# Expert weights split in six half pieces of 1024 columns instead of three pieces of 2048

## The edit

Each piece is handled as two halves of 1024 columns. `WH2` and `WL2` are views of the same `WH` and `WL` with six slots. ScalarE rounds a piece in two instructions, VectorE subtracts in two, TensorE waits for and gives back each half by itself, and the counts of `low_ready`, `high_ready` and `piece_used` double. The loads stay 1 MB each and are still released by the whole piece. In `down` the loops over `k` and over the two halves of the output columns change places, so that a half piece (one `k`) is used up at a time.

```diff
@@ -102,6 +102,8 @@
 SPOS = {p: n for n, p in enumerate(STREAM)}
 NRAW = 7
 NSPLIT = 3
+HALF = PIECE // 2
+NHALF = 2 * NPC
 assert NPC % NRAW == 0 and NPC % NSPLIT == 0
 
 
@@ -351,6 +353,7 @@
         early.close()
         WH = sb("WH", [P, NSPLIT, PIECE], F32R)
         WL = sb("WL", [P, NSPLIT, PIECE], F32R)
+        WH2, WL2 = (t[:, :, :].rearrange("p n (s f) -> p (n s) f", s=2) for t in (WH, WL))
         dense = ExitStack()
 
         def sbd(name, shape, dt=F32):
@@ -604,7 +607,7 @@
                     return
                 if q == SPOS[(2, 0, 0)] - 1:
                     q += 1
-                sp.wait_ge(low_ready, p * (NE * NPC) + e * NPC + q - NRAW + 1)
+                sp.wait_ge(low_ready, p * (NE * NHALF) + e * NHALF + 2 * (q - NRAW + 1))
 
             for q in range(NRAW):
 
@@ -1168,22 +1171,23 @@
                         def at(per, n):
                             return p * (NE * per) + e * per + n
 
-                        def piece(kind, j, half):
-
-                            q = SPOS[(kind, j, half)]
-                            pe.wait_ge(low_ready, at(NPC, q + 1))
-                            n = DM if kind == 2 else COLS
-                            return [t[:, q % NSPLIT, :].rearrange("p (c n) -> p c n", n=n) for t in (WH, WL)]
+                        def half_piece(kind, j, half, part):
+
+                            n = 2 * SPOS[(kind, j, half)] + part
+                            pe.wait_ge(low_ready, at(NHALF, n + 1))
+                            w = DM if kind == 2 else COLS
+                            return [t[:, n % (2 * NSPLIT), :].rearrange("p (c n) -> p c n", n=w) for t in (WH2, WL2)]
 
                         def up(kind, j):
 
                             for half in range(2):
-                                wh, wl = piece(kind, j, half)
                                 for i in range(4):
                                     c = 4 * half + i
+                                    if i % 2 == 0:
+                                        wh, wl = half_piece(kind, j, half, i // 2)
                                     ins = three(psum[2 * (j % 2) + kind][:, :], HGH[:, c, :], HGL[:, c, :],
-                                                wh[:, i, :], wl[:, i, :], c == 0, c == KC - 1)
-                                    if i == 3:
+                                                wh[:, i % 2, :], wl[:, i % 2, :], c == 0, c == KC - 1)
+                                    if i % 2:
                                         ins.then_inc(piece_used, 1)
                                     if j == 1 and kind == 0 and c % 2:
                                         scatter(at, c - 1)
@@ -1206,16 +1210,16 @@
 
                             pe.wait_ge(turned, at(EB, j + 1))
                             for i in parts:
-                                wh, wl = piece(2, j, i)
-                                for half in range(2):
-                                    if j == 0 and i == 0:
-                                        pe.wait_ge(y_copied, at(2, 1 + half))
-                                    for k in range(2):
+                                for k in range(2):
+                                    wh, wl = half_piece(2, j, i, k)
+                                    for half in range(2):
+                                        if j == 0 and i == 0 and k == 0:
+                                            pe.wait_ge(y_copied, at(2, 1 + half))
                                         cols = slice(half * 512, (half + 1) * 512)
-                                        ins = three(psum[4 + half][:, :], ATH[:, j % 2, 2 * i + k, :], ATL[:, j % 2, 2 * i + k, :],
-                                                    wh[:, k, cols], wl[:, k, cols], j == 0 and i == 0 and k == 0,
-                                                    j == EB - 1 and i == 1 and k == 1)
-                                ins.then_inc(piece_used, 1)
+                                        ins = three(psum[4 + half][:, :], ATH[:, j % 2, 2 * i + k, :],
+                                                    ATL[:, j % 2, 2 * i + k, :], wh[:, 0, cols], wl[:, 0, cols],
+                                                    j == 0 and i == 0 and k == 0, j == EB - 1 and i == 1 and k == 1)
+                                    ins.then_inc(piece_used, 1)
 
                         for j in range(EB):
                             if j == 0:
@@ -1512,7 +1516,7 @@
 
                     def copy_sum(at):
 
-                        act.wait_ge(piece_used, at(NPC, NSPLIT))
+                        act.wait_ge(piece_used, at(NHALF, 2 * NSPLIT))
                         for half in range(2):
                             A(YS[:, half * 512:(half + 1) * 512], psum[4 + half][:, :], ACT.Copy).then_inc(y_copied, 1)
 
@@ -1531,8 +1535,10 @@
 
                         def round_piece(q):
                             act.wait_ge(raw_full[q % NRAW], at(16 * (NPC // NRAW), 16 * (q // NRAW + 1)))
-                            act.wait_ge(piece_used, at(NPC, q + 1))
-                            A(WH[:, q % NSPLIT, :], eraw[q % NRAW], ACT.Copy).then_inc(high_ready, 1)
+                            for n in (2 * q, 2 * q + 1):
+                                act.wait_ge(piece_used, at(NHALF, n + 1))
+                                A(WH2[:, n % (2 * NSPLIT), :], eraw[q % NRAW][:, n % 2 * HALF:(n % 2 + 1) * HALF],
+                                  ACT.Copy).then_inc(high_ready, 1)
 
                         def round_turned(j):
                             act.wait_ge(turn_done, at(EB, j + 1))
@@ -1555,7 +1561,7 @@
                                     if j == 1:
                                         act.wait_ge(gst_done, at(1, 1))
                                         A(GST[:, :], psum[7][:, 0:T], ACT.Copy).then_inc(gst_ready, 1)
-                                    act.wait_ge(piece_used, at(NPC, SPOS[(0, j, 1)] + 1 + NSPLIT))
+                                    act.wait_ge(piece_used, at(NHALF, 2 * (SPOS[(0, j, 1)] + 1 + NSPLIT)))
                                     act.wait_ge(ea_ready, at(EB, j + 1))
                                     A(SILU[:, :], psum[2 * (j % 2)][:, :], ACT.Silu).then_inc(esilu_ready, 1)
                         for half in range(2):
@@ -2015,7 +2021,7 @@
                     d.add(V.memset(Y[:, :, :], 0.0))
                     V.memset(small(241), 0.0).then_inc(ea_ready, 1)
                     V.memset(small(242), 0.0).then_inc(scattered, KC)
-                    V.memset(small(243), 0.0).then_inc(piece_used, NSPLIT)
+                    V.memset(small(243), 0.0).then_inc(piece_used, 2 * NSPLIT)
 
 
                     logits, top, index = (t.rearrange("p (a e) -> p a e", a=3)
@@ -2113,13 +2119,15 @@
                         for q in range(NPC):
                             if q == NPC - 1:
                                 low_turned(EB - 1)
-                            dve.wait_ge(high_ready, at(NPC, q + 1))
-                            rest(WL[:, q % NSPLIT, :], eraw[q % NRAW], WH[:, q % NSPLIT, :]).then_inc(low_ready, 1)
+                            for n in (2 * q, 2 * q + 1):
+                                dve.wait_ge(high_ready, at(NHALF, n + 1))
+                                rest(WL2[:, n % (2 * NSPLIT), :], eraw[q % NRAW][:, n % 2 * HALF:(n % 2 + 1) * HALF],
+                                     WH2[:, n % (2 * NSPLIT), :]).then_inc(low_ready, 1)
                             for j in range(EB):
                                 if q == SPOS[(0, j, 0)] + 3 and j >= 1:
                                     low_turned(j - 1)
                                 if q == SPOS[(0, j, 0)] + 5:
-                                    dve.wait_ge(piece_used, at(NPC, SPOS[(1, j, 1)] + 1 + NSPLIT))
+                                    dve.wait_ge(piece_used, at(NHALF, 2 * (SPOS[(1, j, 1)] + 1 + NSPLIT)))
                                     dve.wait_ge(esilu_ready, at(EB, j + 1))
                                     tt_(AM[:, :], SILU[:, :], psum[2 * (j % 2) + 1][:, :], ALU.mult).then_inc(ea_ready, 1)
                                 if q == SPOS[(0, j, 0)] + 5 and j == 3:
```

## The computation

```python
def swiglu(h, w1, w3, w2):
    return (jax.nn.silu(h @ w1) * (h @ w3)) @ w2

def moe(h, router, w1, w3, w2):
    logits = (h @ router).astype(jnp.float32)
    vals, idx = lax.top_k(logits, TOP_K)
    gates = jax.nn.softmax(vals, axis=-1)
    y = jnp.zeros_like(h)
    for e in range(N_EXPERTS):
        g_e = jnp.sum(jnp.where(idx == e, gates, 0.0), axis=-1, keepdims=True).astype(h.dtype)
        y = y + g_e * swiglu(h, w1[e], w3[e], w2[e])
    return y
```

## The kernel as it stood

| | |
|---|---|
| median of three runs | 2210.4 us (2207.85 to 2211.12) |
| the profiled execution's own time | 2209.39 us |
| its span | 2207.6 us |
| TensorE busy | 1970.6 us (89%) |
| VectorE busy | 1486.4 us (67%) |
| ScalarE busy | 993.3 us (45%) |
| mean DMA rate | 250 GB/s |

### Profiler output for the unedited kernel

How to read it: one execution, slowest core, us unless ns; L and a number is a source line. 1 busy time by engine, 2 the same in 40 slices (tenths; PEclk the granted TensorE clock), 3 DMA queues, 4 the chain that set the end, 5 groups by cost and what they waited for, 6 DMA issues and landing times.

```text
span 2207.6 us, 26096 instructions
## 1 busy us (share of the span) xinstructions
PE 1970.6 (89%) x9816; PEld 1502.8 (68%) x9816; DVE 1486.4 (67%) x1522; ACT 993.3 (45%) x1033; POOL 254.2 (12%) x191
## 2 busy tenths in 40 slices
PE   5997688789998994678869999999999999999998
PEld 2784235579996771244657777787777778777776
DVE  0399464435554695544258888888888878788787
ACT  1111321224331202311036677677667676676775
POOL 1149500000001388000000000000000000000000
PEclk9997696699999976776769999999999999999999
DMA  9469463245516593451129999898998989989893
GB/s 362 177 240 327 190 256 112 75 135 186 176 58 254 195 344 125 154 214 67 50 92 336 341 329 347 322 348 318 351 351 311 360 322 341 339 320 361 306 366 147
DMA packets 238516, 552.21 MB, mean 250 GB/s; under 512 B 14792, under 2 KB 43632, under 8 KB 234096
## 3 DMA queue, kind: packets, MB, share of 16 engines
q1 hardware_dynamic: 224736, 475.96, 60.1%
q0 software_dynamic: 5920, 70.23, 8.1%
q10 hardware_dynamic: 7792, 5.08, 0.7%
HBM read 546.16 MB, written 5.08 MB: 250 GB/s over the span
## 4 chain that ended last, share of the span: by engine, by line
PE 45%; DVE 6%; issue 4%; ACT 4%; ACTq 0%; DVEq 0%
PE bank L787 12%; PE bank L789 11%; PE bank L788 11%; DVE WL L1632 3%; ACT WH L1535 2%; PE bank L755 2%; PE bank L1154 2%; PE bank L1076 1%; PE bank L1255 1%; PE bank L813 1%; PE bank L780 1%; PE bank L1006 1%; PE bank L978 1%; PE bank L805 0%; ACT SILU L1560 0%
## 5 line engine op out<-in xcount | busy, mean ns | idle before, releaser
L1632 DVE TENSOR_TENSOR WL<-ring_low,WH 128x2048 fp32r<-128x2048 f32 x369 | 837.2, 2289 | 249.2 <-ACT WH L1535 166.6
L1535 ACT ACTIVATE WH<-ring_low 128x2048 fp32r<-128x2048 f32 x336 | 636.4, 1917 | 210.8 <-PE bank L789 210.7
L787 PE MATMUL bank<-WH,HGH 128*128 128x512 f32 x896 | 363.9, 406 | 21.9 <-DVE WL L1632 21.9
L789 PE MATMUL bank<-WH,HGL 128*128 128x512 f32 x896 | 350.4, 391 | 0.0
L788 PE MATMUL bank<-WL,HGH 128*128 128x512 f32 x896 | 350.0, 391 | 0.0
L787 PEld LDWEIGHTS bank<-WH,HGH 128*128 128x128 f32 x896 | 168.6, 188 | 68.5 <-DVE WL L1632 32.0
L789 PEld LDWEIGHTS bank<-WH,HGL 128*128 128x128 f32 x896 | 168.5, 188 | 36.8
L788 PEld LDWEIGHTS bank<-WL,HGH 128*128 128x128 f32 x896 | 168.9, 188 | 32.5
L787 PE MATMUL bank<-WH,ATH 128*128 128x512 f32 x448 | 179.1, 400 | 0.0
L789 PE MATMUL bank<-WH,ATL 128*128 128x512 f32 x448 | 174.8, 390 | 0.0
L788 PE MATMUL bank<-WL,ATH 128*128 128x512 f32 x448 | 174.7, 390 | 0.0
(11 more groups left out here) (364 smaller groups left out, 2804.0 us busy)
## 6 DMA issues: line engine op xcount, KB each, us to landing
ring_low<-moe_w SPq DMA_DIRECT2D x336, 1024.0 KB, 6.5
ring_low<-ffn_w SPq DMA_DIRECT2D x33, 1024.0 KB, 5.3
ring_low<-w_ada SPq DMA_DIRECT2D x16, 2048.0 KB, 15.6
ring_high<-w_ada SPq DMA_DIRECT2D x8, 2048.0 KB, 17.1
ring_low<-w_in SPq DMA_DIRECT2D x7, 2048.0 KB, 17.5
ring_low<-w_out SPq DMA_DIRECT2D x4, 2048.0 KB, 11.5
ring_high<-w_in SPq DMA_DIRECT2D x3, 2048.0 KB, 8.4
C<-consts SPq DMA_DIRECT2D x1, 1174.0 KB, 17.1
```

What stands on the lines that cost most here:

```text
L787: mm(out, sh, mh, start=start, stop=False)
L789: return mm(out, sl, mh, start=False, stop=stop)
L1535: A(WH[:, q % NSPLIT, :], eraw[q % NRAW], ACT.Copy).then_inc(high_ready, 1)
L1632: return tt_(out, full, high.bitcast(F32), ALU.subtract)
```

## Forecast, written ahead of the run

The prediction took TensorE to set the pace, with only its idle time to win: of 22 to 40 us of waits, less 4 us for the long one, 14 us gone, so 2210.4 - 14 = 2196 us, range 2186 to 2209 us.

## Timing with the edit

Faster: a run takes 1.2% less time than it did.

The kernel takes 2182.04 us (median, 2179.17 to 2185.33) against 2209.12 us for the kernel before: ratio 0.9881, 95% interval 0.9858 to 0.9904, so it is faster by 27 us, or 1.2%. The profiled execution has a span of 2177.0 us, 30.6 us less than before. Of those, 2.7 us lie ahead of the expert stage, where nothing was changed: ScalarE's first rounding begins at 1140.48 us instead of 1143.21 us. (From there to the end the expert stage of the kernel before lasts 1064 us, somewhat more than the 1030 us named further up.)

What follows compares the result with a forecast made beforehand.

Steps and rivals of the forecast that it cites:

- the matmuls stay the same and only idle time can be won: Expert stage: matmuls keep number and shape; TensorE's idle time, 21.9 us in 24 waits or 39.9 us in 56, can be won.
- the first half comes 1.9 us sooner: Chain ScalarE, VectorE, TensorE: first half ready about 1.9 us sooner after its slot is free; mean wait 0.7 us.
- The estimates of 1.04 us for rounding a half and 1.22 us for subtracting it: Time per half piece on ScalarE (1.04 us) and VectorE (1.22 us), estimated from the 2048 and 512 column rows.
- the 4 us forecast: TensorE's longest wait on a low piece, about 6 us, was to survive in part, some 4 us.
- a slot which comes free half a piece earlier: Release of slots by TensorE: a slot comes free half a piece earlier; no separate size given.
- of 22 to 40 us of waits, less 4 us for the long one, I take 14 us as gone: Sum of TensorE's waits in the expert stage: 14 us taken off 2210.4 us, giving 2196 us.
- VectorE's fixed order: VectorE's order also holds waits for TensorE (turned block, `AM`, sums), so part of the idle time stays; no size given.
- the estimate of 50 us on VectorE: Added busy time: about 0.15 us per piece on VectorE, 0.16 us on ScalarE, 50 us in 336 pieces each.
- The slower outcome of 2222 us: VectorE becomes the engine TensorE waits for in each block: a quarter of 50 us shows, nothing won; chance of slower 0.09.
- DMA leaves room: DMA, busy 0.93 of a stretch, leaves room for a stage 2% shorter.

## Looking back

### Why the prediction was right in its mechanism and too small in size

**The main cause.** TensorE set the pace and lost its time in seven waits per expert, on a weight piece that had to pass ScalarE (1.92 us) and then VectorE (2.29 us) whole. Three of the seven were large: two behind a 1.28 us load of ScalarE's activation table (with the silu replaced by a copy, and so without these loads, both went but for 0.16 us of one, and the kernel took 2195.34 us against 2209.05 us), and one behind VectorE's selection of the next expert's rows (read from the timeline alone). In halves VectorE begins after 1.1 us instead of 1.95 us and TensorE after the first half, so these interruptions no longer reach it. An expert takes 127.46 us instead of 130.85 us, and TensorE's waits on pieces fell from 24 to one by the rows of its matmuls, from 56 to one by those of its weight loads. With only ScalarE's and VectorE's work split, and pieces handed over and given back whole, the kernel took 2190.16 us (ratio 0.9918), which is most of the gain; with the hand-over by halves as well it took 2184.98 us (0.9888), which is all of it within the noise: from the first expert matmul to the last both this run and the full change took 1021.9 us, the kernel before 1047.8 us.

**That the matmuls stay the same and only idle time can be won: right.** Exchanging the loops of `down` alone gave a ratio of 1.0006, and the gain is TensorE's idle time: 2.6 and 3.8 us of 200 us before, 0.1 and 0.2 us after.

**That the first half comes 1.9 us sooner and that this exceeds nearly all waits: right.** The estimates of 1.04 us for rounding a half and 1.22 us for subtracting it measured 1.06 and 1.22 us, and only the stage's first wait survived. It survived with 4.3 us (6.2 us before), near the 4 us forecast.

**That a slot which comes free half a piece earlier helps as well: wrong.** With the slots given back by the whole piece, and all else as in the change, the expert matmuls took the same 1021.9 us.

**The step that failed: "of 22 to 40 us of waits, less 4 us for the long one, I take 14 us as gone".** The forecast was 2196 us, the time 2182.04 us. The 22 to 40 us are TensorE's idle time on low pieces (VectorE's part) as its matmuls and as its weight loads show it. Less 4 us they are 18 to 36 us, and the mechanism as stated would remove all of that; the 14 us lie below even the 18, by a discount for which no row gives a size. All of the idle time but the first wait went, and where in the span its true size lies was left open. Read from starts of matmuls the sum is: 23 waits that the profile puts at 15.7 us (21.9 less the first, 6.2), plus 23 x 0.16 us that hide under the drawn length of the matmul before them (0.39 us for a step of 0.23 us) = 19.4 us; 55 restarts (56 waits of the weight loads less the first) at 0.1 us = 5.5 us; 1.9 us at the stage's first piece. Together 26.8 us, against 27.1 us between the medians. The discount came from the belief that VectorE's fixed order, with its own waits for TensorE, would keep part of the idle time. The trace shows that it kept none: VectorE is early at the turned block (46.6 us of waiting for it where it had none), and after the first no piece comes late to TensorE.

**The added work: the estimate of 50 us on VectorE was too high.** Two halves of 1220 ns are 151 ns more than one of 2289 ns, but back to back they overlap: eight took 9.17 us, 1.15 us each. Over an expert VectorE's busy time grew from 108.30 to 110.61 us, so 18 us in eight experts, and ScalarE's, also put at 50 us, from 92.08 to 96.80 us, so 38 us. The slower outcome of 2222 us, in which VectorE becomes the engine that TensorE waits for, did not come: where VectorE was busy 176.00 of 200 us, TensorE was idle for 0.2 us. That DMA leaves room was right: busy 0.92 to 0.93 of a stretch before, it is busy 0.94 and 0.96 after, and no wait of TensorE or ScalarE for a load appears.

### What to carry to other kernels

Where a buffer passes through two engines before a third may use it, the time that counts for a late piece is the sum of the two passes (4.2 us here), and splitting the work lets them overlap; look there first when the third engine waits although both feeders have idle time, and add the smaller release only if a trial shows that it is needed. Size such a gain from the starts of the waiting engine's instructions, not from the idle column: here each wait was worth 0.16 us more than the column said, each restart another 0.1 us, and 32 of the 55 restarts did not show in the idle column of the matmuls at all. If the waits are few and all in the same places of a loop, they can all go at once, so name for each what stands in front of it.

### What the hardware showed beside that

- Changing ScalarE's activation table cost 1.28 us, twice per expert: ahead of the first silu, and again ahead of the next expert's first copy, although some fifty copies in between had run with the silu's table. With a copy in the silu's place the expert stage had no load at all. The Trainium skill ("ScalarE: Activation LUTs", section "Table sets: the hidden batching unit") says that copy is in every set, which agrees; by that the load at the expert's start served no function that was missing. The same page (section "What ACT_TABLE_LOAD costs") gives about 1283 ns for the load, which the trace confirms, and a further 1380 ns of draining, which it does not show: the instruction before ended at 1405.07 us, the load began at 1405.09 us and the next instruction at 1406.38 us.
- After a wait on data, TensorE's first step to the second matmul took 0.34 us instead of 0.23 us. The second weight load began 0.11 us after the first matmul (1410.79 and 1410.68 us); in the steps behind it the two start together (1411.02 us both). What delays it is not shown.
- TensorE's step of 0.23 us stayed the same with VectorE busy 176.00 of 200 us and DMA at 351 GB/s, against 166.49 us and 334 GB/s before; no slowing by the other engines is seen here.
